# Two layers of a hybrid trunk on eight cores: the first transfers in two queues, convolution rows with history, copies ahead of the sample norm, and a part of the final norm on GpSimd

## What was changed

1. Start: the 8 chunks of the first tile's rows go half in SyncE's queue and half in ScalarE's, and PRM moves behind them. WT and the second tile's rows no longer wait for the first tile's last chunk, GpSimd's weights wait only for the first chunk and the WX weights not for the second tile. Each chunk of the second tile has a semaphore of its own. The squares of the first norms have a ring of 12 buffers in R.
2. Order of pass 0: the second tile makes its three A products before its B products; two of the three diagonal builds move behind A steps; GpSimd adds up rows for the LayerNorm sums (`add_conv`), as in the later passes.
3. The GLU rows lie as [3, 8, 132] with four columns of history ahead, so that the write to DRAM and the read back move 132 columns, and the read fills whole rows of GQ. The read of group 1 is issued ahead of the write of group 2.
4. In segment 1 the LayerNorm of the samples (`ln_samples`) comes after the copies of C.
5. In the last pass GpSimd makes the final norm of the first (384-column) tile in two operations for each chunk, with its factor in RS and not in PSUM. ScalarE loads the table of Ln behind the last gate.

```diff
 def first_steps():
-    out = [s for c in range(8) for s in (("sq", "nx", c, t_a), ("sum", "nx", c, t_a))] + rest(t_a)[8:]
-    out += [("u", "", i, t_a) for i in range(2)] + [("a", "", 0, t_a)] + squares(t_b)[:NSQ] + [("a", "", j, t_a) for j in (1, 2)]
-    out += [s for c in range(8) for s in ([("sq", "nx", c, t_b)] if c >= NSQ else []) + [("sum", "nx", c, t_b)]] + rest(t_b)[8:]
-    return out + [("u", "", i, t_b) for i in range(2)] + [("a", "", j, t_b) for j in range(3)]
+    out = [s for c in range(8) for s in sq(t_a, c) + sums(t_a, c)] + rest(t_a)
+    out += [("u", "", i, t_a) for i in range(2)] + [("a", "", 0, t_a)] + sq(t_b, 0, 1) + [("a", "", 1, t_a)] + sq(t_b, 2, 3, 4)
+    out += [("a", "", 2, t_a)] + sq(t_b, 5, 6, 7) + sums(t_b, *range(8)) + rest(t_b)
+    return out + [("a", "", j, t_b) for j in range(3)] + [("u", "", i, t_b) for i in range(2)]
...
-            out += [("c", 0, tiles[0]), ("ln", 0, None)] + [("c", 0, t) for t in tiles[1:]] + [("silu", 0, None)]
+            out += [("c", 0, tiles[0]), ("ln", 0, None)] + [("c", 0, t) for t in tiles[1:]]
+            out += ([("ln_s", 0, None)] if seg else []) + [("silu", 0, None)]
...
-            if n > 0 and g == 5:
+            if g == 5:
                 pe.wait_ge("ln_acc", n)
...
+                if what == "ple" and m == 7 and t is SEG_TILES[1][-1]:
+                    warm(AF.Ln)
+        t = SEG_TILES[0][0]
+        for c in range(1, 8, 2):
+            nc.scalar.dma_start(out=self.H[:, c, t.h0:t.h0 + t.w], in_=self.xt[:, c, t.h0:t.h0 + t.w]).then_inc(*M.dma("x_in%d_t0" % c))
+        nc.scalar.dma_start(out=self.PRM[:], in_=self.prm).then_inc(*M.dma("prm_in"))
...
-                    for j in range(3):
-                        build_diag(0, j)
+                    build_diag(0, 0)
+                if n == 0 and what == "a" and (m, t.li) in ((0, 0), (0, 1), (1, 1)):
+                    if t.li == 0:
+                        build_diag(0, 1)
+                    else:
+                        build_diag(0, 2, m)
...
             elif what == "fo":
-                final(kind, n, m, t)
+                if kind == "nx" or t.li > 0:
+                    final(kind, n, m, t)
...
-        load(0)
-        load(1)
-        pool.wait_ge("x_in7", 0)
-        for i in range(2, NSLOT):
+        pool.wait_ge("x_in0_t0")
+        for i in range(NSLOT):
             load(i)
         nc.gpsimd.dma_start(out=self.PW[:], in_=self.pw).then_inc(*M.dma("pw_in"))
-        pool.wait_ge("x_in_t1")
...
+        for what, kind, m, t in STEPS[LAST] + TAIL[LAST]:
+            if what == "fo" and kind == "fin" and t.li == 0:
+                pool.wait_ge("rs", kind, LAST, t.idx)
+                h = self.H[:, m, t.h0:t.h0 + t.w]
+                chained(nc.gpsimd.tensor_tensor(h, h, self.root(kind, LAST, t), op=ALU.mult))
+                nc.gpsimd.tensor_scalar(h, h, self.gain(kind, LAST, m), None, op0=ALU.mult
+                                        ).then_inc(*M.inc("fo_pool", kind, LAST, m, t.idx))
...
         def load_x(t):
-            for c in range(8):
+            for c in range(0, 8, 1 if t.idx else 2):
...
         def shuffle_out(n, j):
+            sp.wait_ge("glu_past", n)
             sp.wait_ge("glu", n, j, SEG_TILES[PASSES[n][1]][-1].idx)
             nc.sync.dma_start(out=self.gd[n, j].rearrange("(s p m) -> p s m", s=8, p=128),
-                              in_=self.MIX[:, j, 0:1024].rearrange("p (s m) -> p s m", s=8)).then_inc(*M.dma("gd%d" % j, n))
+                              in_=self.GLU[:, j, :, :]).then_inc(*M.dma("gd%d" % j, n))
 
         def shuffle_in(n, j):
             sp.wait_ge("gd%d" % j, n)
-            nc.sync.dma_start(out=self.GQ[:, j * 8:j * 8 + 8, 4:132], in_=self.gd[n, j].rearrange("(p q m) -> p q m", p=128, q=8)
+            nc.sync.dma_start(out=self.GQ[:, j * 8:j * 8 + 8, :], in_=self.gd[n, j].rearrange("(p q m) -> p q m", p=128, q=8)
                               ).then_inc(*M.dma("gq%d" % j, n))
...
-        nc.sync.dma_start(out=self.PRM[:], in_=self.prm).then_inc(*M.dma("prm_in"))
+        load_x(SEG_TILES[0][0])
         nc.sync.dma_start(out=self.BKF[:], in_=self.blk).then_inc(*M.dma("blk_in"))
         nc.sync.dma_start(out=self.MSK[:], in_=self.msk).then_inc(*M.dma("blk_in"))
-        load_x(SEG_TILES[0][0])
-        sp.wait_ge("x_in7", 0)
         nc.sync.dma_start(out=self.WT, in_=self.wt[0]).then_inc(*M.dma("wt_in", 0))
         load_x(SEG_TILES[0][1])
...
             shuffle_in(n, 0)
+            shuffle_in(n, 1)
             shuffle_out(n, 2)
-            shuffle_in(n, 1)
             shuffle_in(n, 2)
```

More of the change, by code:

```diff
@@ L137, in first_steps, with sq, sums @@
     t_a, t_b = SEG_TILES[0]
-    def squares(t):
-        return [("sq", "nx", c, t) for c in range(8)]
+    def sq(t, *cs):
+        return [("sq", "nx", c, t) for c in cs]
+    def sums(t, *cs):
+        return [("sum", "nx", c, t) for c in cs]
     def rest(t):
-        return [("sum", "nx", c, t) for c in range(8)] + [("norm", "nx", 0, t)] + [("nm", "nx", c, t) for c in range(8)]
-    out = [s for c in range(8) for s in (("sq", "nx", c, t_a), ("sum", "nx", c, t_a))] + rest(t_a)[8:]
-    out += [("u", "", i, t_a) for i in range(2)] + [("a", "", 0, t_a)] + squares(t_b)[:NSQ] + [("a", "", j, t_a) for j in (1, 2)]
-    out += [s for c in range(8) for s in ([("sq", "nx", c, t_b)] if c >= NSQ else []) + [("sum", "nx", c, t_b)]] + rest(t_b)[8:]
-    return out + [("u", "", i, t_b) for i in range(2)] + [("a", "", j, t_b) for j in range(3)]
+        return [("norm", "nx", 0, t)] + [("nm", "nx", c, t) for c in range(8)]
+    out = [s for c in range(8) for s in sq(t_a, c) + sums(t_a, c)] + rest(t_a)
+    out += [("u", "", i, t_a) for i in range(2)] + [("a", "", 0, t_a)] + sq(t_b, 0, 1) + [("a", "", 1, t_a)] + sq(t_b, 2, 3, 4)
+    out += [("a", "", 2, t_a)] + sq(t_b, 5, 6, 7) + sums(t_b, *range(8)) + rest(t_b)
+    return out + [("a", "", j, t_b) for j in range(3)] + [("u", "", i, t_b) for i in range(2)]
 def later_steps(n):
@@ L213, in h_label @@
     if n + 1 <= 1:
-        return ("x_in%d" % c, t.idx) if t.idx == 0 else ("x_in_t%d" % t.idx,)
+        return ("x_in%d_t%d" % (c, t.idx),) if t.idx < 2 else ("x_in_t%d" % t.idx,)
     return "h", "ple", n - 1, c, t.idx
@@ L240, in declare @@
         self.blk = di("blk", [128, 128]); self.msk = di("msk", [128, 16])
-        self.gd = self.nc.dram_tensor("gd", [LAST + 1, 3, 128 * 1024], BF16).ap()
+        self.gd = self.nc.dram_tensor("gd", [LAST + 1, 3, 128 * 8 * 132], BF16).ap()
         self.yd = self.nc.dram_tensor("yd", [LAST + 1, 3, 128 * 1024], BF16).ap()
@@ L285, in carve @@
             return v
-        self.MIX = carve("R", [8, SEGW], BF16)
+        self.GLU = carve("R", [3, 8, 132], BF16)
+        early = at["R"] = self.mix_at(8) * 2
         self.NP = carve("R", [8, SEGW], BF16)
         sums = at["R"]
-        early = 8 * SEGW * 2
         self.UTW = {first: [carve("R", [8, 130], F32, lo=(early if first else sums) + i * 4160) for i in range(4)]
@@ L293, in alloc @@
         self.YQ = carve("R", [NQ, 128], F32)
+        self.XQ = [carve("R", [512], BF16, lo=sums + i * 1024) for i in range(12)]
         self.YM = carve("R", [NQ, 128], BF16, lo=at["R"])
@@ L340, in alloc @@
         self.YSS = self.SQ[1][:, 384:432].rearrange("p (a b) -> p a b", a=3)
-        self.GC = sb("GC", [128, NQ, 4], BF16)
+        self.GC = sb("GC", [128, 3, 8, 4], BF16)
         self.VC = sb("VC", [128, 3, 2], F32)
@@ L349, in rings @@
     def rings(self):
-        self.sig_of, self.sq_of, self.fin_of = {}, {}, {}
+        self.sig_of, self.sq_of, self.fin_of, self.first_of = {}, {}, {}, {}
         def ring(of, size):
@@ L360, in ring @@
             return put
-        sig, sq, fin = ring(self.sig_of, 2), ring(self.sq_of, NSQ), ring(self.fin_of, 8)
+        sig, sq, fin, first = ring(self.sig_of, 2), ring(self.sq_of, NSQ), ring(self.fin_of, 8), ring(self.first_of, 12)
         for n, (l, seg) in enumerate(PASSES):
@@ L369, in rings @@
                 elif what == "sq":
-                    sq((kind, n - 1, m, t.idx), ("sum", kind, n - 1, m, t.idx))
+                    first((kind, n - 1, m, t.idx), ("sum", kind, n - 1, m, t.idx))
             for what, j, t in self.mix_order(n):
@@ L403, in mix_order, with mix_at, mix @@
         return out + [("c", 2, t) for t in tiles] + [("pool", 0, None)] + gates(2, 3, 4, 5)
+    def mix_at(self, k):
+        return k * SEGW if k < 3 else 3 * 8 * 132 + (k - 3) * SEGW
+    def mix(self, k):
+        return self.R[:, self.mix_at(k):self.mix_at(k) + SEGW]
     def slot(self, i):
@@ L428, in root @@
     def root(self, kind, n, t):
-        if kind == "mlp":
+        if kind == "mlp" or kind == "fin" and t.li == 0:
             return self.RS[:, t.lo:t.lo + t.w]
@@ L507, in sums @@
             key = (kind, n, c, t.idx)
-            q = self.FQ[self.fin_of[key][0]] if kind == "fin" else self.SQ[self.sq_of[key][0]]
+            if n < 0:
+                q = self.XQ[self.first_of[key][0]]
+            else:
```

(88 more changed lines are left out.)

5 lines of the change are left out of this document (1 added, 4 removed).

## What the kernel has to compute

```python
def trunk_layer(h, p_i, st_a, st_p, st_c, pos0, ...):
    n = rms_norm(h, g_mix)
    z = n @ w_in
    a_v, a_g, u_b, c_b, c_c, c_x = jnp.split(z, ...)      # 384, 384, 256, 384, 384, 384 columns
    glu = a_v * jax.nn.sigmoid(a_g)
    ge = jnp.concatenate([st_a, glu], axis=1)
    ya = causal_depthwise_conv(ge, conv_a_w) + conv_a_b   # width 31
    out_a = jax.nn.silu(layer_norm(ya, ln_a_g, ln_a_b))
    ue = jnp.concatenate([st_p, u_b], axis=1)
    pooled = multiscale_pool(ue, pos0)                    # trailing means over 2, 4, 8, 16
    out_b = (pooled per group @ pool_w) * pool_scale
    ve = jnp.concatenate([st_c, c_c * c_x], axis=1)
    out_c = c_b * causal_depthwise_conv(ve, conv_c_w)     # width 3
    h = h + jnp.concatenate([out_a, out_b, out_c], axis=-1) @ w_out
    m = rms_norm(h, g_mlp)
    h = h + jnp.square(jax.nn.relu(m @ w_up)) @ w_down
    gate = jax.nn.sigmoid(rms_norm(h, g_ple) @ w_ple_gate)
    h = h + gate * (p_i @ w_ple_proj)
    return h, new_a, new_p, new_c

# DEPTH = 2 layers, then y = rms_norm(h, final_norm_g)
```

## The kernel as it stood

| what | before |
|---|---|
| time, median of 3 runs | 1560.29 us (1557.44 to 1561.73) |
| profiled execution | 1554.25 us; span of its slowest core 1553.2 us |
| TensorE busy | 1478.5 us (95%) |
| VectorE, ScalarE, GpSimd busy | 761.5, 571.9, 443.9 us |
| TensorE busy, 0 to 20 / 20 to 40 / 40 to 60 / 60 to 80 us | 4.68 / 13.03 / 15.17 / 16.12 us |
| granted clock there | 1.00 / 0.91 / 0.83 / 1.00 |
| TensorE and VectorE busy, 1540 to 1553 us | 1.48 and 9.13 us |
| first-tile rows H<-xt, issue to landing | 10.7 us median |
| mean DMA rate, whole span | 92 GB/s; 155 GB/s in the first 70 us |

### One profiled run, no edit

One profiled execution on the slowest core, in us unless ns is written; L12 is line 12 of the kernel. 1 busy time (PEld: TensorE's weight loads), 2 busy tenths in 40 slices (PEclk: granted clock), 3 DMA queues, 4 the chain that ended last, 5 costly groups with the idle time before them and its releaser, 6 DMA issues.

```text
span 1553.2 us, 25547 instructions; the slowest of 8 cores (1540.0 to 1553.2 us)
## 1 busy us (share of the span) xinstructions
PE 1478.5 (95%) x8696; PEld 840.4 (54%) x8770; DVE 761.5 (49%) x1318; ACT 571.9 (37%) x1135; POOL 443.9 (29%) x661
## 2 busy tenths in 40 slices
PE   4799999999899999999999999999998999999996
PEld 1354444445665666666565544444566566666654
DVE  4464433432876444372368444343187644433267
ACT  2355543002253653211235544300225365321045
POOL 1514351112612551111441625111161255111110
PEclk9899999999999999999999999999999999999998
DMA  8727554455536548435466455445553754553643
GB/s 174 132 60 173 78 92 70 88 80 88 103 57 98 78 69 150 70 57 94 72 104 115 72 83 90 73 85 80 89 104 64 93 78 68 87 84 81 124 109 111
DMA packets 116636, 142.74 MB, mean 92 GB/s; under 512 B 50496, under 2 KB 59616, under 8 KB 116448
## 3 DMA queue, kind: packets, MB, share of 16 engines
q0 software_dynamic: 59408, 106.08, 45.0%
q1 hardware_dynamic: 57104, 35.04, 8.3%
HBM read 232.13 MB, written 16.95 MB: 160 GB/s over the span
## 4 chain that ended last, share of the span: by engine, by line
PE 86%; DVE 5%; DMA 4%; issue 3%; ACT 1%; SPq 0%; DVEq 0%; POOL 0%; ACTq 0%; POOLq 0%
PE pb L471 49%; PE pb L696 28%; PE pb L484 5%; DMA R<-gd 2%; PE pb L509 1%; DMA WS<-w_in 1%; PE pb L554 1%; PE pb L569 1%; DMA H<-xt 1%; DVE H L929 1%; DVE RS L1089 1%; DVE RS L1090 0%; DVE R L1074 0%; DVE R L1100 0%; SPq L1377 0%
## 5 line engine op out<-in xcount | busy, mean ns | idle before, releaser
L471 PE MATMUL pb<-N,WS 128*128 128x384 bf16 (+2 forms) x3588 | 632.2, 337 | 14.6 <-DVE R L1100 7.2
L471 PEld LDWEIGHTS pb<-N,WS 128*128 128x128 bf16 x3616 | 354.6, 98 | 284.5 <-issue 20.1
L696 PE MATMUL pb<-R,WS 128*128 128x512 bf16 (+2 forms) x2540 | 457.7, 337 | 1.1
L696 PEld LDWEIGHTS pb<-R,WS 128*128 128x128 bf16 x2560 | 250.1, 98 | 196.9 <-issue 1.0
L1180 DVE TENSOR_SCALAR pb<-pb 128x512 f32<-128x512 f32 (+2 forms) x320 | 189.4, 596 | 257.5 <-PE pb L471 238.6
L781 ACT ACTIVATE SQ<-H 128x512 bf16<-128x512 f32 (+2 forms) x256 | 139.5, 547 | 446.7 <-DVE H L1187 390.5
L881 ACT ACTIVATE R<-pb 128x512 bf16<-128x512 f32 (+2 forms) x320 | 162.1, 514 | 211.6 <-DVE pb L1180 211.2
L471 PE MATMUL pb<-R,WS 128*128 128x512 bf16 (+2 forms) x1005 | 190.3, 339 | 4.1 <-ACT R L841 3.1
L1186 DVE TENSOR_TENSOR pb<-pb,RS 128x512 f32<-128x512 f32 (+2 forms) x80 | 47.6, 596 | 287.6 <-PE pb L696 287.4
L1255 POOL DMA_DIRECT2D WS<-w_down x128 | 67.7, 532 | 383.9 <-PE pb L696 285.9
L471 PEld LDWEIGHTS pb<-R,WS 128*128 128x128 bf16 x1016 | 99.6, 98 | 83.1 <-issue 6.6
(11 more groups left out here) (142 smaller groups left out, 1101.6 us busy)
## 6 DMA issues: line engine op xcount, KB each, us to landing
WS<-w_up POOLq DMA_DIRECT2D x128, 256.0 KB, 4.2
WS<-w_down POOLq DMA_DIRECT2D x128, 256.0 KB, 4.4
WS<-w_in POOLq DMA_DIRECT2D x59, 256.0 KB, 5.2
WS<-w_out POOLq DMA_DIRECT2D x32, 256.0 KB, 5.3
WS<-w_pg POOLq DMA_DIRECT2D x32, 256.0 KB, 4.4
H<-xt SPq DMA_DIRECT2D x16, 256.0 KB, 10.7
yt<-H SPq DMA_DIRECT2D x2, 2048.0 KB, 11.3
gd<-R SPq DMA_DIRECT2D x12, 256.0 KB, 2.9
```

Of the source, the lines that this page charges most:

```text
L471: ins = nc.tensor.matmul(pb[:, 0:cols], self.slot(i)[:, k0 + k, :], rhs(k), start=(at == 0), stop=(at == len(order) - 1))
L696: ins = nc.tensor.matmul(pb[:, 0:t.w], self.slot(i)[:, k, :], self.HID[:, kq * 8 + k, t.lo:t.lo + t.w], start=(kq == 0 and k == 0), stop=( ...
```

## Forecast, written ahead of the run

TensorE is busy 95% of the span, so gains lie where it waits: 8 + 3.8 + 1 + 3 + 2.5 = 18 us, of which 16 us kept for collisions among early transfers; predicted 1544 us, range 1535 to 1556 us.

## Timing with the edit

New time over old: 1.0067, so slower.

The changed kernel takes 1570.84 us (median of 16 runs) against 1559.92 us for the kernel before: the ratio is 1.0067, with a 95% interval of 1.0053 to 1.0082. It is slower by 0.7%, and the interval lies clear of 1. Some executions of either kernel run longer at a lower clock, and the ratios and the times given for the experiments are of the others. The profiled execution took 1562.59 us, with a span of 1561.5 us on its slowest core (before 1553.2 us).

A forecast was written before the change was run, and what follows sets the result against it.

The forecast's parts named there:

- the term for the middle: Waits for read rows outside pass 0's start, 6.6 us: whole rows and earlier read of group 1 save half, 3 us.
- The start: First 76 us: starting weights and second-tile streams without their waits takes 8 us off the second tile's first product at 52.30.
- the B product that now covers the read: Pass 0: second tile's B product, 5.85 us, moved behind the A products, covers read-row waits of 1.57 and 2.26: 3.8 us.
- fewer LayerNorm sums on TensorE: Start of the kernel: fewer LayerNorm sums on TensorE give perhaps 1 us.
- The end: Last gates and norm: first tile's norm on GpSimd shrinks VectorE's backlog by about 2.5 us; early Ln load alone gives little.
- The way to the other side: Start: simultaneous transfers delay first tile's rows several us, GpSimd's sums hold up LayerNorm; ends at 1567 us; chance of slower 0.06.

## Looking back

### Why the prediction was wrong

1. The main cause of the measured loss is one part of the change. To carry four columns of history, the convolution rows grew from 256 to 264 B, packed one behind the other in DRAM. The write of these rows went from 2.9 to 8.6 us (median from issue to landing), and TensorE's waits for the rows read back from 10.4 to 29.0 us. With the rows put back to 256 B and all else left as changed, the kernel took 0.9926 of the time before (0.9905 to 0.9947), against 1.0067 with them. With the rows and the new order alone (the read of group 1 ahead of the write of group 2), on the kernel before, it took 1.0212 (1.0188 to 1.0235). The order is not the cause: with only the order undone the changed kernel took 1573 us.

2. The step that failed is the term for the middle: "with whole rows and the read of group 1 issued earlier I take half of it, 3 us". It looked at the read, whose destination had become whole rows, and passed over the write of the same buffer, whose rows had changed in length and in where they begin. The chain is glu, write, read, convolution, and each of its transfers counts in full when TensorE has run out of other work. The sign of this term was wrong: the write's median alone grew by 5.7 us, and the read's did not fall either (6.7 to 7.0 us), though its pieces were eight times as long. Against the changed kernel with its rows put back to 256 B, both grew: the write from 4.1 to 8.6 us, the read from 4.8 to 7.0 us. The other half of the term, the earlier read, gained nothing either: with it and 256-byte rows the two waits of the middle were 3.90 and 4.65 us, before 3.69 and 2.88 us.

3. The waits cost more than their own length. After a wait of 7.19 us in pass 1 the granted clock was 0.50 (the level of 1.2 GHz), and 20 matmuls took 2.29 us where they take 1.29 us at full clock. The shorter waits of the kernel before did this too (2.34 us for such a group behind the wait of 3.69 us), so only a part is new: the 480 convolution matmuls were busy for 37.1 us, against 32.1 us before and 33.6 us with 256-byte rows.

4. Two properties of the rows were tried apart: that they begin unaligned (not at a multiple of 256 B), and that they are 8 B over 256 B long. In the changed kernel with 256-byte rows, setting their beginnings 264 B apart and nothing else brought the write from 4.1 to 7.1 us and the kernel to 1570 us, all of the loss. In the changed kernel, beginning each 264 B row at a multiple of 512 B brought the write from 8.6 to 5.5 us and the kernel to 1552 us. These are one run each. On the kernel before with only the rows and the order changed, aligning the beginnings took the loss from 2.1 to 1.2%. So both the unaligned beginning and the 8 B over count, and the beginning more in the changed kernel. Their exact split, what the write and the read each contribute, which multiple a row has to begin at (only 256 and 512 B were tried against 264), and the mechanism inside the DMA engines stay open. The Trainium skill (DMA: Bandwidth & Descriptors, section "How a descriptor splits into AXI transactions") says that a descriptor that begins at a multiple of 256 B is split into transactions of 256 B and one for what is left over, and that a transaction has to start from such an address even where it reads less. Counted so, as an estimate, and for the write too, of which the section says nothing, a 256-byte row is one transaction when aligned and two when it is not, and a 264-byte row is two either way. The traces agree in direction. The count doesn't explain why aligned rows of 264 B landed sooner (5.5 us) than unaligned ones (7.1 and 8.6 us), nor a write three times as long.

5. The start was mis-sized. I took 8 us for the earlier weights and second-tile rows and 3.8 us for the B product that now covers the read; with the rows at 256 B the convolution of pass 0 began 5.0 us earlier (65.08 against 70.08 us), and there the wait for the first read did go. But the bytes were the limit, as far as the traces show: between 20 and 40 us the DMA engines were busy throughout in both kernels (mean share 1.05 against 0.97, at 197 against 208 GB/s). The second tile's rows were issued from 6.4 us on and not from 18.5 us, and the last of them still came only at 43.1 us, 30.4 us after its issue, where before they were all there at 42.0 us (over the eight cores 40.8 to 45.3 us, before 38.9 to 42.3). These are ScalarE's squares that waited for them, before and after, and the last of the rows in the chain of waits after:

```profile
42.01 1.67 ACT L781 ACTIVATE SQ<-H 128x512 bf16<-128x512 f32 x3 [8.10 <-DMA H<-xt]
...
43.22 0.63 ACT L800 ACTIVATE R<-H 128x512 bf16<-128x512 f32 x1 [2.77 <-DMA H<-xt]
...
12.75 30.39 DMA H<-xt
```

TensorE waited 3.0 us for that last square at 43.99 us. What was gained came from the weights (the first tile's second A product began at 29.99 against 36.29 us) and from squares made as each chunk landed. (The 10.7 us for the rows H<-xt in the table of the profile before is a median over both tiles' rows, not over the first tile's alone.)

6. The rest of the convolution phase of pass 0 gained nothing, though fewer LayerNorm sums on TensorE had been put at 1 us. With 256-byte rows TensorE there met new waits, 3.41 us for ScalarE's squares and 1.19 us for GpSimd's sums. The 5.0 us were 4.3 us by pass 1.

7. The end was forecast at 2.5 us, and its mechanism gave 1.6 us. On the slowest cores the gates of the last pass took 35.1 us against 38.3 us, from the first product to the last, in the changed kernel and with 256-byte rows. VectorE's lighter load is about half of these 3.2 us: from the first 272-column gate to the last one it was 8.9 us against 10.4 us, on all eight cores. The other half is luck of the core that is compared: in the second and third gate of the kernel before a low clock (0.83 granted from 1500 to 1510 us) cost 1.7 us, and this happened on five of its cores, on three of the changed kernel's and on three with 256-byte rows. Behind the last gate product nothing changed: 16.2 us before, 16.6 us after, 15.9 us with 256-byte rows.

8. The way to the other side that I named, early transfers that hold up the first rows and GpSimd's sums, is not what made the kernel slower: the first tile's products began earlier (19.81 against 21.87 us), the wait for GpSimd's sums was the 1.19 us of point 6, and with those parts in place and 256-byte rows the kernel was faster than before by 0.7%. That time lies inside the range I gave, but not for the reasons given: the start brought 4.3 us where 12.8 us were forecast, the middle, from pass 1 to pass 3's output product, about 0.5 us of 3, the end 1.6 us of 2.5 and as much again by luck. The forecast of 1.0% stood on a right direction for the start and the end, and on a term of the middle whose rows cost 1.4%.

### What to carry to other kernels

A few columns added to the rows of a DRAM buffer move nearly every row off its alignment: look at the length and the beginning of the pieces on both sides of both transfers, not only on the side that gets simpler. Price a change of layout by the landing time of the nearest transfer of the same form, and where there is none, time that transfer by itself first. When several parts are changed together, time each one alone: here half of one part of five hid a gain of 0.7%.

### What the runs showed of the hardware

I had not expected 3% more bytes to triple a transfer: 128 by 8 rows of 256 B, packed and aligned, landed in 2.9 to 4.1 us (medians on the slowest cores of two kernels), the same rows with 264 B, packed, in 8.6 to 10.4 us (of three kernels). Nor that rows of 256 B would be nearly as slow, 7.1 us, once they begin 264 B apart. Nor that a read of whole 2112-byte pieces from that buffer (7.0 us) would be no quicker than one that scatters the same data in 256-byte pieces (6.7 us in the kernel before, 4.8 us in the changed kernel with 256-byte rows).
